# Expert gate and up weights loaded in two halves, with a semaphore for each half

### What does this kernel compute?

```python
def moe_ffn(x, router_w, router_b, w_gate, w_up, w_down, s_gate, s_up, s_down):
    ...
    def body(y, blk):
        tok, wt, e = blk
        xb = x[tok]
        hb = jax.nn.silu(xb @ w_gate[e]) * (xb @ w_up[e])      # w_gate[e], w_up[e]: 1024 x 256
        return y.at[tok].add((hb @ w_down[e]) * wt[:, None]), None   # w_down[e]: 256 x 1024
    ...
    shared = (jax.nn.silu(x @ s_gate) * (x @ s_up)) @ s_down
    return y + shared
```

### What does the change do?

Each load of an expert's gate or up weights becomes two DMAs of 512 KB, one for rows kk 0 to 3 and one for rows 4 to 7 of every partition. The first halves count on `gu0`/`gu1` and the second halves on the new `gh0`/`gh1`. TensorE signals `up_half` after row 3 and waits for the second half ahead of row 4. SyncE refills the first halves of a pair's places at `up_half` and the second halves at `up`.

```diff
@@ -279,8 +279,8 @@
 
 
 EXPERT_SEMAPHORES = dict(
-    experts="router gu0 gu1 dn0 dn1 dn_extra",
-    moe="mixed variance1 root1 normed1 tables shared_w shared_wd xT_psum xT dve x_high parts logits scores selected places "
+    experts="router gu0 gu1 gh0 gh1 dn0 dn1 dn_extra",
+    moe="up_half mixed variance1 root1 normed1 tables shared_w shared_wd xT_psum xT dve x_high parts logits scores selected places "
             "table_sb table_dram "
             "table_back shared_up shared_h shared_silu shared_hT_psum shared_hT "
             "match match_bf quad_gates slot_gates gates_read silu h up gather_a gather_b xsel_a xsel_b turned turned_sb "
@@ -289,12 +289,13 @@
             "unused y_ready variance root resid1 centred1 act_ln normed stored eps")
 
 
-def load_up(sp, k, d, layer, slot, e, sem):
-
-    sp.dma_start(k.w_up[slot][:, 0:1].rearrange("p a k f -> p a (k f)"),
-                 d.moe_w_gate[layer, bass.ds(e, 1)].rearrange("e (p k) f -> p e (k f)", k=KD)).then_inc(sem, 16)
-    sp.dma_start(k.w_up[slot][:, 1:2].rearrange("p a k f -> p a (k f)"),
-                 d.moe_w_up[layer, bass.ds(e, 1)].rearrange("e (p k) f -> p e (k f)", k=KD)).then_inc(sem, 16)
+def load_up(sp, k, d, layer, slot, e, half, sem):
+
+    rows = slice(half * KD // 2, (half + 1) * KD // 2)
+    for i, weights in enumerate((d.moe_w_gate, d.moe_w_up)):
+        sp.dma_start(k.w_up[slot][:, i:i + 1, rows].rearrange("p a k f -> p a (k f)"),
+                     weights[layer, bass.ds(e, 1)].rearrange("e (p k) f -> p e k f", k=KD)[:, :, rows].rearrange("p e k f -> p e (k f)")
+                     ).then_inc(sem, 16)
 
 
 def load_down(sp, place, d, layer, e, sem):
@@ -307,7 +308,8 @@
     sp.dma_start(k.router_b[:], d.router_b[layer:layer + 1].to_broadcast([P, N_EXP])).then_inc(x.router, 16)
     for e in range(2):
         places_0_1_free(e)
-        load_up(sp, k, d, layer, e, e, x.gu0)
+        load_up(sp, k, d, layer, e, e, 0, x.gu0)
+        load_up(sp, k, d, layer, e, e, 1, x.gh0)
     for e in range(2):
         load_down(sp, k.w_down[e], d, layer, e, x.dn0)
 
@@ -399,13 +401,16 @@
         return k.w_up[slot][:, :, kk, :]
 
 
-    def pe_up(slots, i, taken=None):
+    def pe_up(slots, i, taken=None, rest=None):
 
         for kk in range(KD):
             if taken is not None and kk == KD - 2:
                 nc.tensor.wait_ge(s.xsel_a, taken)
             if taken is not None and kk == KD - 1:
                 nc.tensor.wait_ge(s.xsel_b, taken)
+            if rest is not None and kk == KD // 2:
+                last.then_inc(s.up_half, 1)
+                nc.tensor.wait_ge(*rest)
             for e in range(2):
                 own = (2 * i + e) * SLOTS
                 last = nc.tensor.matmul(k.psum[e * SLOTS:(e + 1) * SLOTS, 6, :], xsel[:, kk, own:own + SLOTS],
@@ -478,7 +483,7 @@
     def flat(ap):
         return ap.rearrange("p a b -> p (a b)")
 
-    gu, dn = [x.gu0, x.gu1], [x.dn0, x.dn1]
+    gu, gh, dn = [x.gu0, x.gu1], [x.gh0, x.gh1], [x.dn0, x.dn1]
 
     def sync(sp):
         mixer.sync(sp)
@@ -489,7 +494,8 @@
             load_down(sp, k.w_down[e], d, layer, e, dn[1])
         for e in range(2, 4):
             sp.wait_ge(s.mixed, 1 + e)
-            load_up(sp, k, d, layer, e, e, gu[1])
+            load_up(sp, k, d, layer, e, e, 0, gu[1])
+            load_up(sp, k, d, layer, e, e, 1, gh[1])
         sp.dma_start(shared_wd, d.shared_w_down[layer].rearrange("(j p) n -> p j n", p=P)).then_inc(s.shared_wd, 16)
         sp.wait_ge(s.normed1, NT)
         for i, src in enumerate((d.ln2_g, d.ln2_b)):
@@ -497,9 +503,12 @@
 
 
         def refill_up(p, i, par):
+            sp.wait_ge(s.up_half, p - 1)
+            for j in range(2):
+                load_up(sp, k, d, layer, 2 * par + j, 4 * i + 2 * par + j, 0, gu[par])
             sp.wait_ge(s.up, p - 1)
             for j in range(2):
-                load_up(sp, k, d, layer, 2 * par + j, 4 * i + 2 * par + j, gu[par])
+                load_up(sp, k, d, layer, 2 * par + j, 4 * i + 2 * par + j, 1, gh[par])
 
         for e in range(4, 6):
             load_down(sp, extra_down[e - 4][:], d, layer, e, x.dn_extra)
@@ -530,7 +539,8 @@
                                          max_val=N_EXP - 1) for j in range(2)]
                 sp.wait_ge(s.combined, i + PAIRS + 2)
                 for j, e in enumerate(experts):
-                    load_up(sp, k, d, layer, 2 + j, e, gu[1])
+                    for half in range(2):
+                        load_up(sp, k, d, layer, 2 + j, e, half, gu[1])
                     load_down(sp, k.w_down[2 + j], d, layer, e, gu[1])
         if fetch_next is not None:
             fetch_next(sp)
@@ -613,7 +623,7 @@
             pe.wait_ge(gu[par], 64 * (turn + 1))
             if not beginning:
                 pe.wait_ge(s.h, p)
-            pe_up(slots, i, 4 * q + 4 if i == 0 else None).then_inc(s.up, 1)
+            pe_up(slots, i, 4 * q + 4 if i == 0 else None, (gh[par], 64 * (turn + 1))).then_inc(s.up, 1)
             if beginning:
                 shared_up(1, range(KD)).then_inc(s.shared_up, 1)
             else:
@@ -693,7 +703,7 @@
                 pe_gather_two(5).then_inc(s.gather_a, 1)
                 pe.wait_ge(s.xsel_a, i + 4 * QUADS + 1)
                 pe.wait_ge(s.xsel_b, i + 4 * QUADS + 1)
-                pe.wait_ge(gu[1], 96 * i + 64 * (PAIRS // 2) + 96)
+                pe.wait_ge(gu[1], 160 * i + 64 * (PAIRS // 2) + 160)
                 pe_up((2, 3), 0).then_inc(s.up, 1)
                 pe.wait_ge(s.h, i + PAIRS + 1)
                 pe_turn()
```

### What does the profiler show before the change?

The page is one execution under the profiler, slowest core; times in us unless marked ns, Lnnn a source line. Parts: engine busy times, 40 slices in busy tenths (PEclk is TensorE's granted clock), DMA queues, the critical chain, the costliest instruction groups (busy, mean ns, idle before and its releaser), DMA issues.

```text
span 1353.8 us, 16202 instructions
## 1 busy us (share of the span) xinstructions
PE 1306.0 (96%) x6237; PEld 655.2 (48%) x6237; DVE 419.1 (31%) x899; ACT 309.5 (23%) x671; POOL 28.2 (2%) x101
## 2 busy tenths in 40 slices
PE   7999999999999999999979999999999999999996
PEld 5877854344343434444336555444434343443432
DVE  3667364112121121212133655421212212121213
ACT  4354331112111211111121343112111211111112
POOL 1003000000000000000000000000000000000000
PEclk9999989999999999999999998999999999999998
DMA  9315056899999999999992618399999999999992
GB/s 340 127 44 215 1 240 257 324 375 418 418 418 416 417 419 418 417 417 419 418 350 81 248 62 347 150 357 374 418 418 418 416 418 418 418 417 418 418 417 102
DMA packets 93653, 446.27 MB, mean 330 GB/s; under 512 B 9975, under 2 KB 12458, under 8 KB 60330
## 3 DMA queue, kind: packets, MB, share of 16 engines
q1 hardware_dynamic: 93222, 445.51, 81.7%
q10 hardware_dynamic: 388, 0.17, 0.1%
HBM read 444.60 MB, written 1.05 MB: 329 GB/s over the span
## 4 chain that ended last, share of the span: by engine, by line
PE 81%; DMA 12%; DVE 3%; ACT 1%; SPq 1%; issue 1%; DVEq 0%
PE psum L411 28%; PE psum L473 12%; DMA w_up_ring<-in_moe_w_up 12%; PE psum L424 9%; PE psum L465 7%; PE psum L1975 4%; PE psum L2117 4%; PE psum L1095 3%; PE psum L569 2%; PE psum L1538 2%; PE psum L1384 1%; PE psum L1134 1%; PE psum L450 1%; PE psum L602 1%; SPq L294 1%
## 5 line engine op out<-in xcount | busy, mean ns | idle before, releaser
L411 PE MATMUL psum<-w_up_ring,moe_x_selected 128*64 128x512 f32 x2048 | 450.8, 593 | 8.0 <-DMA w_up_ring<-in_moe_w_up 8.0
L411 PEld LDWEIGHTS psum<-w_up_ring,moe_x_selected 128*64 128x64 f32 x2048 | 146.2, 137 | 302.0 <-issue 284.9
L473 PE MATMUL psum<-w_down_ring,moe_hT 128*64 128x512 f32 x992 | 226.5, 598 | 0.9 <-ACT moe_hT L765 0.9
L967 DVE SCALAR_TENSOR_TENSOR moe_h<-moe_silu,moe_slot_gate,psum 128x256 f32<-128x256 f32 x64 | 30.7, 480 | 386.6 <-ACT moe_silu L758 386.6
L473 PEld LDWEIGHTS psum<-w_down_ring,moe_hT 128*64 128x64 f32 x992 | 65.7, 136 | 129.7 <-issue 128.3
L758 ACT ACTIVATE moe_silu<-psum 128x256 f32<-128x256 f32 x64 | 24.7, 385 | 415.2 <-PE psum L411 415.2
L985 DVE TENSOR_TENSOR moe_out_low<-psum,moe_out_high 128x512 fp32r<-128x512 f32 x64 | 44.3, 692 | 233.6 <-ACT moe_out_high L770 233.6
L465 PE MATMUL psum<-moe_out_high,moe_matchT 128*128 128x512 f32 x256 | 113.8, 444 | 0.0
L424 PE MATMUL psum<-moe_match,moe_x_high 128*128 128x448 f32 x256 | 102.4, 400 | 0.0
L465 PE MATMUL psum<-moe_out_low,moe_matchT 128*128 128x512 f32 x256 | 101.4, 396 | 0.0
L424 PE MATMUL psum<-moe_match,moe_x_low 128*128 128x448 f32 x256 | 93.3, 364 | 0.0
(11 more groups left out here) (498 smaller groups left out, 1120.8 us busy)
## 6 DMA issues: line engine op xcount, KB each, us to landing
w_up_ring<-in_moe_w_gate SPq DMA_DIRECT2D x128, 1024.0 KB, 13.1
w_up_ring<-in_moe_w_up SPq DMA_DIRECT2D x128, 1024.0 KB, 15.3
w_down_ring<-in_moe_w_down SPq DMA_DIRECT2D x124, 1024.0 KB, 14.8
w_up_ring<-in_ev_w_in SPq DMA_DIRECT2D x4, 2048.0 KB, 14.2
w_up_ring<-in_od_w_in SPq DMA_DIRECT2D x4, 2048.0 KB, 15.4
w_up_ring<-in_ev_w_out SPq DMA_DIRECT2D x2, 2048.0 KB, 7.8
moe_w_down_extra<-in_moe_w_down SPq DMA_DIRECT2D x4, 1024.0 KB, 16.5
w_up_ring<-in_od_w_out SPq DMA_DIRECT2D x2, 2048.0 KB, 7.7
```

The costliest lines, as they stand in the source:

```text
L411: last = nc.tensor.matmul(k.psum[e * SLOTS:(e + 1) * SLOTS, 6, :], xsel[:, kk, own:own + SLOTS], up_view(slots[e], kk), start=kk == 0, sto ...
L473: last = nc.tensor.matmul(k.psum[e * SLOTS:(e + 1) * SLOTS, bank, :], hT[:, j * P + e * SLOTS:j * P + (e + 1) * SLOTS], places[e][:, j, ha ...
```

### How fast was the old version?

| what | before |
| --- | --- |
| time, median of 3 | 1355.67 us |
| the profiled execution's own time | 1355.5 us |
| its span | 1353.8 us |
| PE busy | 1306.0 us (96%) |
| DVE / ACT busy | 419.1 us / 309.5 us |
| DMA over the span | 446.27 MB in 93653 packets, mean 330 GB/s |
| share of the chain that ended last | PE 81%, DMA 12% (all of it the up weights), DVE 3% |
| gate / up / down loads, 1 MB each | 128 / 128 / 124 and 4 into an extra place |
| issue to landing, median | 13.1 / 15.3 / 14.8 us |

### What did the forecast say?

The DMA stream, full at 418 GB/s, was taken to bound the expert stage narrowly. Per layer 11 to 13 us of cost less 5.5 us slack, twice, made 12 to 15 us slower: 1368 us, range 1349 to 1379.

### Faster or slower?

Change in run time: +0.66%.

The changed kernel takes 1364.72 us (median of 4 runs, 1363.43 to 1366.42) against 1355.76 us before (1354.36 to 1356.98). The ratio is 1.0066, with a 95% interval of 1.0053 to 1.0078: 9.0 us slower.

A forecast was written before the change was run, and what follows sets the result against it.

The forecast's parts named there:

- the expert stage is bound by the DMA stream, narrowly: First layer, 400 to 640 us: DMA full at 418 GB/s, 60.2 us per quad, against about 59.1 us of TensorE work.
- packet size slows the stream: Saturated expert stage: 424 GB/s where 8 KB gate and up packets prevail, 403 where 4 KB packets dominate.
- the way to a faster kernel that the forecast named: Expert stage: packet size isn't the brake, 418 GB/s stays, TensorE's waits go, about 1349 us; chance of faster 0.2.
- How much it slows: Gate and up loads: 1.7 to 2.0 us more per quad, about 6.6 quads per layer, 11 to 13 us per layer.
- the doubled completions: Gate and up loads: the change doubles the number of small completion packets; no separate size given.
- What the halves give back: Expert stage of each layer: 5.5 us of slack gained from beginning and refilling by halves.
- the earlier start: TensorE begins when only the first half has landed: worth up to 3.5 us, once per layer.
- the earlier refill: Half an up buffer is freed 3.5 us earlier, closing small fill gaps at a stage's start: about 2 us.
- no more than 8.0 us could be gained: TensorE's waits for gate and up loads: 8.0 us lost in all, the most that could be gained.

### Why the forecast of a slower kernel held, and where it was too large

**The main cause.** The change made the packets of the gate and up weights 4 KB instead of 8 KB, in a stage that hangs on the DMA stream. The stream's rate fell from 418 to 410 GB/s, so the 25.17 MB of a quad (four pairs of experts, one turn of TensorE's loop) took 61.4 instead of 60.2 us. With the 4 KB pieces alone, the number of DMAs, the waits and the refills being as before, the kernel took 1372.33 us against 1356.27: 16.1 us. The schedule of halves gave back about 7 us of it, and 1364.72 us were left, 9.0 us above the kernel before.

**That the expert stage is bound by the DMA stream, narrowly:** this was right. TensorE waited for gate and up weights 8.0 us in all before, 13.2 us after and 22.0 us with the 4 KB pieces alone. In the traces the longer waits are 5.2 us of the change, which cost 9.0, and 14.0 us of the pieces alone, which cost 16.1. In the changed kernel the products of gate and up are also 1.9 us longer in all (452.7 against 450.8 us): a pair's products take twice 3.65 us where a wait parts them, and 7.09 us where none does.

**That packet size slows the stream:** this was right in kind, and the run with the pieces alone shows it. So the way to a faster kernel that the forecast named, that packet size isn't what slows the stream, is closed.
**How much it slows:** this is the term that was mis-sized. The forecast took 403 GB/s from a stretch of 5 us of the kernel before in which 4 KB packets dominated, and so 1.7 to 2.0 us more per quad, 11 to 13 us per layer. (The 2.0 follow from 403 GB/s; the 1.7 would need 406, which no row shows.) With 4 KB packets everywhere the same stretch of 5 us showed 410 GB/s, and the difference per quad is 1.2 us. With the pieces alone, five quads in each layer then show a wait of some 2.1 us, and all waits together grew by 14.0 us, where the forecast had 22 to 26 us for 6.6 quads in each of two layers. A piece of 5 us that lies between two stretches of another packet size did not give the rate of either.

**That the doubled completions add to it:** the forecast named them without a price of their own. They cost little: with each load cut into its even and odd partitions, so 8 KB packets and as many DMAs as in the change, the kernel took 1357.05 us against 1356.13, at 418 GB/s. The interval of that ratio allows 0.7 to 3.5 us; in the trace the part with the expert stages took as long as before (table below).

**What the halves give back:** the forecast had 3.5 us per layer for the earlier start and 2 us for the earlier refill, 11 us in all. About 7 us were measured: 3.2 us for the early start (1369.16 us with it alone, against 1372.33 with the 4 KB pieces alone) and 3.9 us for the earlier refill. The traces, without the start of the program (table below), give 7.7 us in all, 1.3 for the early start and 6.4 for the refill. So the start was overrated (7 us forecast), and the refill (4 us forecast) gives as much as was forecast or more; the split is open by 2 to 3 us. Measured from the kernel that loads by halves and uses them for nothing (1377.82 us), the early start gives 8.7 us, but about 5 of these are falls of TensorE's clock in that kernel (last section). Why the start gives less was not isolated. The trace shows that TensorE begins on the first half and then waits again, 1.46 us, for the second.

**That no more than 8.0 us could be gained:** this stands untried, as no run kept 8 KB packets with halves of rows.

Both misses ran against each other (cost 22 to 26 us forecast, 16 measured; slack 11 forecast, 7 measured), so 1368 us came nearer to 1364.72 than either term to its own measurement, and that is luck.

One part of the profiled executions has nothing to do with the weights. In the first products of the program, before any expert load, TensorE needed 13.94 us for 32 products in the trace of the changed kernel and 11.65 us in that of before. Runs with either loading show either time (11.62 us with even and odd partitions, 11.64 us with the early start only, 13.39 us with the pieces alone). The traces can be compared without it, from the first product of `pe_up` to the last product of the program (starts of both, in us):

| kernel | first of `pe_up` | last product | between | over before |
| --- | --- | --- | --- | --- |
| before | 216.06 | 1341.75 | 1125.7 | |
| changed | 218.72 | 1350.40 | 1131.7 | 6.0 |
| before, 4 KB pieces alone | 218.89 | 1358.32 | 1139.4 | 13.7 |
| changed, halves loaded but not used | 218.74 | 1364.41 | 1145.7 | 20.0 |
| changed, early start only | 216.27 | 1354.38 | 1138.1 | 12.4 |
| before, even and odd partitions | 216.01 | 1341.70 | 1125.7 | 0.0 |

So of the 8.7 us between the spans before and after (1353.8 and 1362.5), 6.0 lie in this part, the expert stages of both layers and the mixer between them, and 2.7 ahead of it. How far the start takes part in the medians, which lie 9.0 us apart, can't be told from one trace per kernel, and so the exact shares are open by 2 to 3 us; the sign and the cause are not.

### What carries over to other kernels?

Before a load is cut for earlier starts or refills, look at what the cut does to the contiguous bytes per partition: in this stage, whose DMA engines are full, 4 KB packets in place of 8 KB were paid in every quad (1.2 us), while the earlier start was gained once per layer. Refilling sooner did not shorten a quad once the queue was full; it put off the waits (in the first layer TensorE's first wait came at 508 us instead of 442, and the quads behind it took 61.4 us or a little more either way). To size such a cost, take the rate over whole periods of the loop, not over a few microseconds in which one kind of transfer happens to dominate.

### What did the hardware show that was not expected?

Which partitions a DMA covers mattered far more here than its size. With gate and up loads of 64 partitions and 8 KB packets the stream ran at 223 GB/s when each load took the lower or the upper 64 partitions (2102.14 us for the kernel), and at 418 GB/s when each took every second partition (1357.05 us). The two also read HBM differently, 512 KB in one piece or every second row of 8 KB, and no run here parts the reading from the landing. The Trainium skill, page "SBUF — State Buffer", section "Door 1: The DMA port swizzle (why `[64,N]` ≈ `[32,N]`)", says that partitions 0 to 63 reach only 8 of the 16 ports on the DMA side, and 64 to 127 the other 8. The trace agrees: half the rate with the engines full, and all of it again when each DMA spans the 128 partitions.

TensorE's clock can make a wait dearer than it looks. When TensorE waited for both halves at once, the granted clock fell from 1.00 to 0.50, the level of 1.2 GHz, behind a wait of 2.34 us, and the next 32 products took 8.78 us instead of 7.09. Three such falls made up most of the 5.5 us by which that kernel (1377.82 us) stood above the one with the 4 KB pieces alone (1372.33 us). One of them came behind a wait of only 2.05 us, while another wait of 2.33 us in the same trace brought no fall, and waits of 2.12 to 2.14 us in the other kernel none, so the length of the wait alone does not decide it. With the early start the longest wait was 1.5 us, and no fall is seen in the loops of the expert stages.
